# Scaling x by its norm on ScalarE instead of VectorE, in a key projection

### Which function is being tuned?

```python
def rms_norm(x, gain):
    xf = x.astype(jnp.float32)
    y = xf * lax.rsqrt(jnp.mean(xf * xf, axis=-1, keepdims=True) + EPS)
    return (y * gain.astype(jnp.float32)).astype(x.dtype)

h = rms_norm(x, norm_gain)                       # x: (4, 4096, 1024)
proj = jnp.einsum('bsd,dc->bsc', h, w_in)        # keys, values, queries, gates
...
ks_r = rope(rms_norm(heads(ks, G), nsa_ks_gain), pos)
kw_r = rope(rms_norm(heads(kw, G), nsa_kw_gain), pos)
kd = rope(rms_norm(heads(k_d, Gd), dsa_k_gain), pos)
...
return x + jnp.einsum('bsc,cd->bsd', mixed, w_out)
```

### What does the change do?

The scaling of x in the tiles of the key projection becomes an activation with a scale per row on ScalarE. It stands there between the reading of the keys and that of the values of the tile two before it. VectorE keeps the reciprocal. Who waited for VectorE's scaled x now waits for ScalarE's.

```diff
@@ load_x, on the DMA queue (the same in x_transpose, on TensorE)
-                    e.wait_ge(v_xn1, t - 2)
+                    e.wait_ge(a_xn1, t - 2)
@@ ScalarE
+            def scale_x(t):
+                k = t % 2
+                e.wait_ge(v_rx, t + 1)
+                act(xn_a[k][:], xt_a[t % 3][:], AF.Copy, scale=st_a[k][:, 2:3]).then_inc(a_xn1, 1)
+
...
             rms(0)
+            scale_x(0)
             rms(1)
             copy_hT(0)
+            scale_x(1)
             rms(2)
...
                 read_keys(t)
+                if t + 2 < NT:
+                    scale_x(t + 2)
                 read_values(t)
                 key_std(t)
@@ VectorE
             def rms(t):
-                k = t % 2
                 e.wait_ge(a_rms, t + 1)
-                e.reciprocal(out=st_a[k][:, 2:3], in_=st_a[k][:, 1:2]).then_inc(v_ord, done.tick())
-                e.wait_ge(v_ord, done.n)
-                ts(xn_a[k][:], xt_a[t % 3][:], st_a[k][:, 2:3], None, ALU.mult).then_inc(v_xn1, 1)
+                e.reciprocal(out=st_a[t % 2][:, 2:3], in_=st_a[t % 2][:, 1:2]).then_inc(v_rx, 1)
```

More of the change, by code:

```diff
@@ L393, in build @@
         a_rms = sem("a_rms")
+        a_xn1 = sem("a_xn1")
         a_hT1 = sem("a_hT1")
@@ L409, in build @@
         v_wK = sem("v_wK")
-        v_xn1 = sem("v_xn1")
+        v_rx = sem("v_rx")
         v_kss = sem("v_kss")
@@ L585, in store @@
                 e.dma_start(out=y[i * 128:(i + 1) * 128, :], in_=xr[:]).then_inc(d_y, 16)
-            e.wait_ge(v_xn1, NT)
+            e.wait_ge(a_xn1, NT)
             e.wait_ge(a_sq, NT)
@@ L632, in x_transpose @@
             def x_transpose(t):
-                e.wait_ge(v_xn1, t + 1)
+                e.wait_ge(a_xn1, t + 1)
                 if t >= 1:
```

### Where does the old version spend its time?

One profiled execution on the slowest core, in us unless ns is written; L12 is line 12 of the kernel. 1 busy time (PEld: TensorE's weight loads), 2 busy tenths in 40 slices (PEclk: granted clock), 3 DMA queues, 4 the chain that ended last, 5 costly groups with the idle time before them and its releaser, 6 DMA issues.

```text
span 1610.4 us, 36311 instructions; the slowest of 8 cores (1605.3 to 1610.4 us)
## 1 busy us (share of the span) xinstructions
PE 1222.0 (76%) x10973; PEld 617.4 (38%) x11124; DVE 1162.9 (72%) x1927; ACT 1091.1 (68%) x1402; POOL 739.5 (46%) x854
## 2 busy tenths in 40 slices
PE   2676766766788787787878787887878878879886
PEld 1444544422333333333433333433334333334442
DVE  3777775268767778887979697868969689689400
ACT  2555553456656767677686878778797796788874
POOL 2568864778674575471726171704417035020201
PEclk9989997877877999789999999999999899899998
DMA  7555644200101100101010001010000100000001
GB/s 225 147 167 158 173 141 133 86 22 7 51 7 43 45 16 18 44 3 45 13 34 16 30 2 44 2 44 2 16 30 2 44 2 2 29 2 2 28 2 40
DMA packets 37608, 77.08 MB, mean 48 GB/s; under 512 B 6832, under 2 KB 16048, under 8 KB 37168
## 3 DMA queue, kind: packets, MB, share of 16 engines
q1 hardware_dynamic: 37424, 74.75, 15.6%
HBM read 66.34 MB, written 8.39 MB: 46 GB/s over the span
## 4 chain that ended last, share of the span: by engine, by line
PE 37%; DVE 17%; ACT 16%; issue 15%; POOL 8%; DMA 4%; DVEq 1%; SPq 1%; ACTq 0%; POOLq 0%; another core or an unknown queue 0%
PE p_pp L626 18%; ACT s_ET L902 11%; PE p_ff L626 11%; PE p_oo L626 7%; DVE s_SC L1115 4%; DVE s_junk L1306 3%; DMA s_wst<-wQ 3%; POOL s_ktmp2a L1460 2%; ACT s_junk L902 2%; POOL s_ktmpb L1481 1%; PE p_ff L629 1%; POOL s_wQb L1453 1%; DMA s_xta<-x_all 1%; DVE s_kbufa L1107 1%; DVE s_krota L1107 1%
## 5 line engine op out<-in xcount | busy, mean ns | idle before, releaser
L902 ACT ACTIVATE s_ET<-p_pp 128x1024 bf16<-128x1024 f32 x644 | 650.3, 1025 | 145.7 <-PE p_oo L626 142.2
L1306 DVE TENSOR_SCALAR_CACHE_REDUCE s_junk<-s_SC,s_thr 128x512 uint8<-128x512 f32 (+14 forms) x165 | 429.6, 2604 | 18.2 <-DVE s_thr L1107 0.5
L626 PEld LDWEIGHTS p_oo<-s_Vaug,s_ET 128*128 128x128 bf16 x4960 | 227.5, 101 | 176.8 <-issue 104.3
L626 PE MATMUL p_oo<-s_Vaug,s_ET 128*128 128x65 bf16 x4960 | 271.0, 200 | 12.8 <-ACT s_OcmpA L902 10.4
L1115 DVE SCALAR_TENSOR_TENSOR s_SC<-s_junk,s_wi,s_SC 128x512 f32<-128x512 bf16 (+1 forms) x213 | 162.0, 761 | 43.6 <-ACT s_junk L902 24.0
L626 PE MATMUL p_pp<-s_QnT,s_KT 64*128 64x512 bf16 x696 | 147.1, 416 | 59.2 <-ACT s_ET L902 54.8
L1481 POOL TENSOR_TENSOR s_OselA<-s_OselA,s_cfB 128x512 f32<-128x512 f32 x16 | 17.1, 1071 | 364.5 <-DVE s_cfB L1107 139.8
L626 PE MATMUL p_pp<-s_i,s_negd 128*128 128x512 bf16 x483 | 159.2, 402 | 9.8 <-issue 9.2
L902 ACT ACTIVATE s_junk<-p_ff 128x1024 bf16<-128x1024 f32 (+1 forms) x142 | 139.6, 983 | 39.3 <-PE p_ff L626 22.5
L626 PE MATMUL p_pp<-s_QdT,s_KT 64*128 64x512 bf16 x544 | 112.1, 402 | 70.2 <-ACT s_ET L902 63.8
L626 PE MATMUL p_ff<-s_wQb,s_xhb 128*128 128x512 bf16 (+1 forms) x598 | 147.0, 378 | 20.9 <-ACT s_xhb L902 13.5
(11 more groups left out here) (180 smaller groups left out, 2087.2 us busy)
## 6 DMA issues: line engine op xcount, KB each, us to landing
s_xta<-x_all SPq DMA_DIRECT2D x32, 512.0 KB, 4.2
s_wst<-wQ SPq DMA_DIRECT2D x32, 291.5 KB, 4.1
s_wst<-w SPq DMA_DIRECT2D x32, 256.0 KB, 3.6
s_xt<-x_own SPq DMA_DIRECT2D x16, 512.0 KB, 3.8
s_xr<-x_own SPq DMA_DIRECT2D x16, 512.0 KB, 3.6
y<-s_xr SPq DMA_DIRECT2D x16, 512.0 KB, 2.7
s_wst<-wO SPq DMA_DIRECT2D x16, 256.0 KB, 3.1
s_csa<-cs_all SPq DMA_DIRECT2D x32, 64.0 KB, 1.8
```

The source lines that it names most:

```text
L626: return e.matmul(out, lhsT=lhsT, rhs=rhs, start=start, stop=stop, skip_group_check=True)
L902: return e.activation(out=out, in_=in_, func=func, **kw)
L1306: e.tensor_scalar(out=junk8[:, 0:n], in0=SC[:, 0:n], scalar1=thr[:, 0:1], scalar2=None, op0=ALU.is_ge, op1=ALU.add, accum_out=thr[:, 1:2]) ...
```

### What were the times without the change?

| | |
|---|---|
| time, median of 3 runs | 1628.14 us (1612.38 to 1641.24) |
| the profiled execution | 1611.91 us, span 1610.4 us |
| busy, share of the span | TensorE 76%, VectorE 72%, ScalarE 68%, GpSimd 46% |
| 210 to 250 us, busy of 40 us | TensorE 28.00, VectorE 30.57, ScalarE 21.45, GpSimd 21.17 us |
| 130 to 170 us, busy of 40 us | TensorE 25.85, VectorE 30.99, ScalarE 21.39, GpSimd 32.57 us |

### Did it help?

The edit hardly moved the run time (-0.48%).

| | before | after |
|---|---|---|
| time, median of 20 runs | 1614.61 us (1611.05 to 1641.24) | 1606.08 us (1603.03 to 1624.38) |
| span of the slowest core, profiled execution | 1610.4 us | 1602.8 us |
| mean span of the 8 cores, same execution | 1607.8 us | 1598.2 us |
| end of the last s_krota, mean of the 8 cores | 267.1 us | 254.1 us |

The ratio is 0.9952, with a 95% interval of 0.9939 to 0.9965: 7.8 us faster (5.6 to 9.8). The median of 1628.14 us that stands ahead of the prediction came from three runs; twenty runs put the kernel before at 1614.61 us, and that is the level to compare with.

What follows compares the result with a forecast made beforehand. The prediction took the closed path of each key-projection tile, 32 tiles at 7.2 us, as the bound. Gains of 12.8 us over 29 tiles plus 0.7 us in the opening, from 1628.14 us, gave 1614 us, between 1596 and 1629.

Steps and rivals of the forecast that it cites:

- 12.8 us for 29 tiles: Key projection: without s_xna on VectorE, 29 more tiles run like the last ones, 0.44 us less each, 12.8 us together.
- That the two engines hinder each other: Key projection tiles: GpSimd's second multiplication takes 1.18 us beside VectorE's s_xna, 0.72 us in last tiles without x to scale.
- Taking the scaling off VectorE alone would give nothing: Key projection tiles: the 0.96 us scaling of x fits into time in which VectorE waits for GpSimd anyway.
- ScalarE takes the pass out of idle time: Key projection tiles: ScalarE's added pass, about 1.05 us, fits its 2.57 us idle before the root, adding nothing to the path.
- The way to 1643 us: Key projection: scaling holds ScalarE's queue, the root comes late, 0.5 us in each of 29 tiles; slower by over 2%: 0.02.
- The opening gives 0.7 us: Kernel's opening: VectorE reaches its weight conversions earlier without the scaling, which may give 0.7 us more.
- Later stages stay as they are, and move up by the same 13 us: Stages after the key projection: unchanged in themselves, they start earlier by the projection's whole gain, 13 us.

### Why was the prediction right, and where its sum was too large?

The main cause of the gain is that VectorE's scaling of x held up GpSimd. GpSimd's second multiplication of the swapped halves lies on the path that sets the time of a tile, and it took 1.17 us beside the scaling (1.14 on the mean of the tiles) and 0.72 us without it. The tile shrank from 7.19 to 6.73 us, and the projection of the 32 tiles ended at 254.1 in place of 267.1 us. The prediction said this from the last tiles of the kernel before, which have no x to scale, and forecast 12.8 us for 29 tiles plus 0.7 for the opening; 13.0 us were measured at the end of the projection. Of them 12.7 us are the multiplications (35.7 us before, 23.0 after): on every core 28 of the 32 were held up.

That the two engines hinder each other was only a reading then. Three further kernels settle it. With x scaled on both engines the multiplication took 1.14 us again, the projection ended at 267.2 us and nothing was gained (ratio 1.0033, 0.9994 to 1.0072). With a sum over three quarters of each row of x on VectorE at the same place, as long as the scaling (0.95 us), the multiplication took 0.72 us and the ratio was 0.9906 (0.9890 to 0.9921). And with the scaling left on VectorE, in the form that also writes out a sum, it took 0.73 us and the ratio was 0.9900 (0.9883 to 0.9916). So moving the work to ScalarE was not what paid; taking that one form of instruction away from beside GpSimd was.

The rows also show that the order decides which of the two pays. Three rows of the kernel before, one from the opening, where GpSimd is idle, and two from the one tile in which the scaling started late:

```profile
23.97 0.75 DVE L1111 TENSOR_SCALAR s_xna<-s_xta,s_st1a 128x1024 bf16<-128x1024 f32 x1
...
193.15 1.28 DVE L1111 TENSOR_SCALAR s_xna<-s_xta,s_st1a 128x1024 bf16<-128x1024 f32 x1 [0.46 <-DVE s_st1a L1131]
193.17 0.72 POOL L1460 TENSOR_TENSOR s_ktmp2a<-s_kbufa,s_csa 128x256 f32<-128x256 f32 x1
```

Alone the scaling took 0.75 us. In the other tiles it began about 0.37 us before the multiplication, took 0.96 us and ended 0.59 us before the multiplication did (150.65 and 151.24 us): the multiplication bore most of the cost. In the tile at 193 us both began within 0.02 us; the multiplication took its 0.72 us undisturbed, and the scaling bore all of the cost, with 1.28 us. So GpSimd isn't slowed by VectorE's work as such: the one that comes second is held up. Whether VectorE stood still in that tile or ran slower isn't shown, since the summing form takes the same 1.28 us without any GpSimd beside it. The Trainium skill, SBUF — State Buffer, section Who interferes with whom, says that VectorE and GpSimd share one pair of ports as an exclusive lock, that tensor_scalar can take it in a two-port mode, and that the form that writes out its accumulator and tensor_reduce do not. By that page the two replacements had to leave GpSimd alone, and the traces agree: 0.72 and 0.73 us against 1.14.

Point by point, for the rest of the prediction:

- "Taking the scaling off VectorE alone would give nothing" by VectorE's own time: right. VectorE's wait for GpSimd before the last addition of the rotation only grew, from 0.83 to 1.44 us, and with the sum in the scaling's place, which fills that time again, the tile stayed at 6.74 us.
- ScalarE takes the pass out of idle time: right, with little to spare. It took 1.15 us, not the 1.05 of the squaring; before the root of the keys' sums ScalarE still waited about 1.8 us in most tiles, and in a few not at all. The way to 1643 us, a late root, did not come about: in all 32 tiles the root started 0.09 or 0.10 us after VectorE's sum, as in the kernel before.
- The opening gives 0.7 us, by earlier weight conversions: 0.3 us of it in one trace of the changed kernel, 0.9 us in another. On the mean of the cores VectorE's conversions ended 0.46 us earlier in the first of them, and GpSimd's first multiplication of the rotation began at 40.70 in place of 41.03 us (40.17 us in the other). The addition that ends the first rotation (s_krota) came 0.77 us earlier, but 0.45 us of that is the shorter multiplication of the first tile.
- "Later stages stay as they are, and move up by the same 13 us": this is the term that was mis-sized. The projection ended 13.0 us earlier, the mean span of the cores fell by 10.0 us (1608.0 to 1598.0 us over several runs, the kernel before from the second comparison), and the time, which the slowest core sets, by 7.8 us (5.6 to 9.8). In a second comparison of the same two kernels they were 13.6, 11.9 and 11.5 us (8.7 to 14.1, from the ratio 0.9929 of 0.9913 to 0.9946 and 1615.0 us). The stages after the projection took 1328 to 1348 us from core to core and run to run, longer where TensorE's granted clock was lower: in one execution the same stretch of the program took 46.19 us on a core at a mean granted clock of 0.85 and 52.16 us on another at 0.74. The loss does not belong to the moved scaling: with idle work put in so that its later stages started about 13 us later, the changed kernel had a mean span of 1604.1 us, 4.0 us below the kernel before, though its projection ended only 0.4 us earlier. What sets the clock in those stages is open.
- The forecast of 1614 us was counted from a median of 1628.14 us in three runs; in twenty the kernel before took 1614.61 us. The start was 13.5 us too high and the forecast gain 5.7 us too large (13.5 against 7.8), which is why 1606.08 us came out 8 us below the forecast and still inside its range. That the two errors partly cancel is luck: counted from 1614.61 us the same sum gives 1601 us, and the measured time lies 5 us above that.

### What carries over to other kernels?

A long GpSimd instruction on the path is worth comparing with the same instruction at a place where VectorE does something else: here the last turns of the loop, which leave work out, had that comparison in the trace already. Before work is moved off VectorE for GpSimd's sake, try another form of the same VectorE instruction; here a slower one (1.28 against 0.98 us) gave at least as much (ratio 0.9900 against 0.9929 for the move to ScalarE). A gain of less than one per cent in an early stage of a kernel on eight cores should be read at the end of that stage: here the later stages hid 2 to 5 of its 13 us.

### What did the runs show of the hardware that was not expected?

A VectorE pass that takes longer by itself can be the better one: the plain scaling of 128x1024 took 0.98 us and cost GpSimd 0.42 us a tile, the scaling that also sums took 1.28 + 0.08 us and cost it nothing.

The trace of the kernel before already had that comparison, in a later stage, where VectorE works in the summing form and GpSimd multiplies the queries at the same shape as the keys:

```profile
709.51 2.35 DVE L1306 TENSOR_SCALAR_CACHE_REDUCE s_junk<-s_SC,s_thr 128x2048 uint8<-128x2048 f32 x1
709.58 0.73 POOL L1459 TENSOR_TENSOR s_ktmp2b<-s_kq,s_gcs 128x256 f32<-128x256 f32 x1
710.27 0.73 POOL L1460 TENSOR_TENSOR s_ktmp2b<-s_kq,s_gcs 128x256 f32<-128x256 f32 x1
```

GpSimd's first multiplication of the keys took 1.18 us in every kernel here, with the same shapes as the second one at 0.72 and as both of the queries at 0.73. It starts 0.04 to 0.1 us after VectorE's s_ktmpa, a multiplication of 0.69 us with two inputs in SBUF, so it may be held up in the same way; that was not tried. The same page of the Trainium skill, SBUF — State Buffer, section Who interferes with whom, says that a VectorE instruction with two inputs in SBUF contends with a GpSimd instruction that reads SBUF. No run here separates it.

Within one execution the same stretch of the program took 46.19 us on one core and 52.16 us on another, at mean granted clocks of TensorE of 0.85 and 0.74. For all stages after the projection the cores at 0.90 took 1341.3 to 1348.3 us over eight traces, those at 0.92 1328.2 to 1339.2 us.
